# One layer of a hybrid decoder on 8 cores: tokens phase by phase inside each chunk, u two blocks ahead of the recurrence, sigmoid for u, layer norm by whole channels, padded products

**Profiler page.** One profiled execution on the slowest core, in us unless ns is written; L12 is line 12 of the kernel. 1 busy time (PEld: TensorE's weight loads), 2 busy tenths in 40 slices (PEclk: granted clock), 3 DMA queues, 4 the chain that ended last, 5 costly groups with the idle time before them and its releaser, 6 DMA issues.

```text
span 954.6 us, 16954 instructions; the slowest of 8 cores (945.0 to 954.6 us)
## 1 busy us (share of the span) xinstructions
PE 858.5 (90%) x5768; PEld 475.8 (50%) x5768; DVE 576.1 (60%) x892; ACT 393.1 (41%) x838; POOL 164.8 (17%) x230
## 2 busy tenths in 40 slices
PE   5899998888965899999999999999995889899996
PEld 2446665565743565665544444555652334344542
DVE  3578135645501989647578682487751689744568
ACT  2462445444433830442246524456651750111243
POOL 2300102322320010210057000021100000000036
PEclk9899999999986899999999999999997999899998
DMA  9934845767792269695453769557787059673003
GB/s 226 177 61 78 129 83 96 122 92 134 110 151 53 45 119 203 130 243 85 145 133 139 142 175 203 145 137 185 185 163 156 11 168 187 174 131 59 33 23 155
DMA packets 107959, 123.75 MB, mean 130 GB/s; under 512 B 82834, under 2 KB 86034, under 8 KB 101731
## 3 DMA queue, kind: packets, MB, share of 16 engines
q0 software_dynamic: 20944, 59.02, 37.4%
q1 hardware_dynamic: 86932, 63.65, 23.5%
HBM read 154.81 MB, written 28.57 MB: 192 GB/s over the span
## 4 chain that ended last, share of the span: by engine, by line
PE 66%; DMA 10%; DVE 9%; issue 7%; ACT 3%; POOL 2%; SPq 1%; DVEq 0%; ACTq 0%; POOLq 0%
PE ps L315 38%; PE ps L324 17%; DMA c_d<-co 6%; PE ps L402 3%; DVE mT L1209 2%; PE pst L351 2%; DMA u_d<-ur 2%; DMA slab<-wslab 1%; PE ps L686 1%; POOL reps L1344 1%; DVE Sout L1013 1%; PE ps L590 1%; DVE FT L1179 1%; ACT on L829 1%; DVE S L1106 1%
## 5 line engine op out<-in xcount | busy, mean ns | idle before, releaser
L315 PE MATMUL ps<-hA,slab 128*128 128x384 bf16 (+1 forms) x1472 | 246.2, 325 | 20.3 <-ACT sg L818 5.5
L315 PE MATMUL ps<-hB,slab 128*128 128x512 bf16 (+2 forms) x1088 | 234.7, 373 | 18.7 <-DVE Sout L1013 12.9
L315 PEld LDWEIGHTS ps<-hA,slab 128*128 128x128 bf16 x1472 | 142.2, 98 | 117.7 <-issue 33.4
L315 PEld LDWEIGHTS ps<-hB,slab 128*128 128x128 bf16 x1088 | 105.1, 99 | 137.0 <-issue 31.6
L1284 POOL DMA_DIRECT2D slab<-wslab x48 | 26.9, 563 | 407.5 <-PE ps L315 322.2
L1209 DVE SCALAR_TENSOR_TENSOR mT<-gT,ps 128x384 bf16<-128x384 bf16 (+2 forms) x40 | 75.3, 2155 | 5.9 <-PE ps L315 5.9
L402 PE MATMUL ps<-rep,wc 128*128 128x128 bf16 x640 | 48.6, 220 | 12.4 <-POOL reps L1344 7.8
L324 PE MATMUL ps<-slab,x1T 128*128 128x512 bf16 x256 | 58.5, 379 | 0.0
L900 ACT ACTIVATE gT<-ps 128x384 bf16<-128x384 f32 (+2 forms) x40 | 20.7, 521 | 91.4 <-PE ps L315 90.6
L315 PE MATMUL ps<-za,slab 128*128 128x384 bf16 (+2 forms) x320 | 58.3, 342 | 0.0
L1288 POOL TENSOR_SCALAR small<-small 128x1 f32<-128x1 f32 (+3 forms) x51 | 25.0, 491 | 191.5 <-ACT on L829 133.3
(11 more groups left out here) (179 smaller groups left out, 1266.4 us busy)
## 6 DMA issues: line engine op xcount, KB each, us to landing
slab<-wslab POOLq DMA_DIRECT2D x48, 1024.0 KB, 12.2
xt<-x_p SPq DMA_DIRECT2D x16, 512.0 KB, 11.1
S0f<-sgla SPq DMA_DIRECT2D x16, 512.0 KB, 5.9
gss<-Sout SPq DMA_DIRECT2D x16, 512.0 KB, 4.9
y_p<-xt SPq DMA_DIRECT2D x15, 512.0 KB, 2.7
xa<-x_p SPq DMA_DIRECT2D x8, 512.0 KB, 15.3
u_d<-ur SPq DMA_DIRECT2D x16, 256.0 KB, 6.0
c_d<-co SPq DMA_DIRECT2D x16, 256.0 KB, 5.2
```

What stands on the lines that cost most here:

```text
L315: ins = pe.matmul(p[:, 0:n], lhsT=sl[:, k * 512 + off:k * 512 + off + 128], rhs=src[:, k, c0:c0 + n], start=(k == 0), stop=(k == 7))
```

**Starting point.**

| what | value |
|---|---|
| three runs | 962.62 us median, 958.85 to 1022.42 |
| profiled execution: its time, the span of its slowest core | 955.7 us, 954.6 us |
| busy: PE, VectorE, ScalarE, GpSimd | 858.5 us (90%), 576.1 (60%), 393.1 (41%), 164.8 (17%) |
| chain of waits: PE, DMA, VectorE, issue, ScalarE | 66%, 10%, 9%, 7%, 3% |
| line L315 (all feature-major products), 48 matmuls of 384 or 32 of 512 columns back to back | 7.37 us, 7.01 us |
| one of them by its own record, 384 and 512 columns | 327 ns, 385 ns |
| store of one block to `c_d`, issue to landing | 5.2 us median |
| VectorE, `ur` L1124, 512 columns, x16 | 1065 ns each |

**Task.**

```python
h = rmsnorm(x, g_pre)
q, k, v, z_a, r, glu_in, z_b, g_a, g_b = jnp.split(h @ w_in, SPLIT_POINTS, axis=-1)
q = q * (GLA_DK ** -0.5)                      # 4 heads, dk 128, dv 256
log_a = jax.nn.log_sigmoid(r @ w_a_up + b_a_up) / GLA_TAU
o, s_new = gla_chunked(q, k, v, log_a, s0)    # S_t = diag(a_t) S_{t-1} + k_t^T v_t,  o_t = q_t S_t
y_a = (rmsnorm(o, g_gla) * jax.nn.silu(z_a)) @ w_a_out
glu_a, glu_g = jnp.split(glu_in, 2, axis=-1)
u = glu_a * jax.nn.sigmoid(glu_g)
cv, new_buf = causal_dwconv(u, conv_buf, w_dw, b_dw)          # width 31, per channel
cv = jax.nn.silu(layernorm(cv, g_ln, b_ln))                   # over the 1024 channels
y_b = (cv * jax.nn.silu(z_b)) @ w_b_out
x = x + (jax.nn.sigmoid(g_a) * y_a + jax.nn.sigmoid(g_b) * y_b) @ w_o
x = x + jax.nn.sigmoid(x @ w_pg) * (p @ w_pe)
y = rmsnorm(x, g_final)                       # prompt: 8 x 2048 tokens, sample: 128 sequences x 4 tokens
```

**Modification.** Inside each chunk of 128 tokens, the host now hands the tokens over phase by phase (16 tokens of one residue modulo 8, then the next), and puts the prompt's output back in order. The causal mask follows that order; the decay's running sum is still taken in time order, by a strided read of `rT` on PE and a strided read and write of the exponentials on ScalarE. What was reordered with a stride before (u, z_b, and the eviction of `yb`) now moves in runs of 16 elements, and the `yb` product reads `cv` in runs of 16. The glu products of blocks 0 and 1 come ahead of the loop, and step j does those of block j + 2 and the convolution of block j. u is made with a sigmoid instead of 1 + tanh, which drops the factor 2 and GpSimd's doubling of the sample's past. g_b products fill the last steps, and the `stat` sums come ahead of g_b block 6. The layer norm works on whole channels instead of blocks of columns. Products over 17 or 64 rows are padded to 128.

```diff
-S_KQ, S_ZA, S_U = {0: 0, 1: 1, 2: 2, 3: 3}, {2: 4, 6: 5}, {1: 6, 3: 7, 5: 8, 7: 9}
+S_KQ, S_ZA, S_U0, S_U = {0: 0, 1: 1, 2: 2, 3: 3}, {1: 4, 4: 5, 7: 6}, {1: 7}, {3: 8, 6: 9}
...
-    zr = [over(rKD, 1024 * i, f"zr{i}", [128, 512], BF16, 8192) for i in range(4)]
+    zr = [over(rKD, 2176 * i, f"zr{i}", [128, 1088], BF16, 8192) for i in range(3)]
...
-    sg = [over(rT0, 23680 + 1024 * i, f"sg{i}", [128, 512], BF16, 25728) for i in range(2)]
+    SG = [[over(rT0, 23680 + 1024 * i, f"sg{f}{i}", [128, 512], BF16, 25728) for i in range(2)] for f in range(2)]
+    SG[0].append(over(rT0, 60032, "sg02", [128, 512], BF16, 64128))
...
-    kdpad = over(rT0, 64128, "kdpad", [64, 512], BF16, END)
+    kdpad = over(rT0, 64128, "kdpad", [128, 512], BF16, END)
...
+    LT = [over(rT0, 26112 + 4352 * i, f"LT{i}", [128, 1088], F32, 34816) for i in range(2)]
...
-    by_phase = lambda a: a.rearrange("p (n o) -> p o n", o=8)
-    phases = lambda a: a.rearrange("p (o n) -> p o n", o=8)
+    in_chunks = lambda a: a.rearrange("p (j o i) -> p j o i", o=8, i=16)
+    by_chunk = lambda a: a.rearrange("p (o j i) -> p j o i", o=8, i=16)
+    by_time = lambda a: a.rearrange("p (j o i) -> p j i o", o=8, i=16)
...
+    of_chunk = lambda t, hd, j: t[:, 512 * j + 128 * hd:512 * j + 128 * hd + 128]
+    over_chunks = lambda t, hd, c0, m: t[:, 0:4096].rearrange("p (j h t) -> p h j t", h=4, t=128)[:, hd, c0 // 128:(c0 + m) // 128]
+    of_sample = lambda t, hd: t[:, 4096 + 64 * hd:4160 + 64 * hd]
+    split = lambda a: a.rearrange("p (j t) -> p j t", t=128)
...
+            for k in range(8):
+                ins = pe.matmul(p[:, 0:m], lhsT=w(k), rhs=by_chunk(cv[:, k, 0:1024])[:, c0 // 128:(c0 + m) // 128], start=(k == 0), stop=(k == 7))
+            if m < n:
+                for k in range(8):
+                    ins = pe.matmul(p[:, m:n], lhsT=w(k), rhs=cv[:, k, 1024:1088], start=(k == 0), stop=(k == 7))
+            ins.then_inc(*g_yb.up(hf, c, b))
...
-            w = wup[0:17, hd * 128:(hd + 1) * 128]
+            w = wup[:, hd * 128:(hd + 1) * 128]
...
-                ins = pe.matmul(p[:, 0:m], lhsT=w, rhs=rT[0:17, c0:c0 + m], start=True, stop=True)
+                ins = pe.matmul(p[:, 0:m], lhsT=w, rhs=by_time(rT[:, c0:c0 + m]), start=True, stop=True)
                 if m < n:
-                    ins = pe.matmul(p[:, m:n], lhsT=w, rhs=rT[0:17, 1024:1088].rearrange("p (i s) -> p s i", i=4), start=True, stop=True)
+                    ins = pe.matmul(p[:, m:n], lhsT=w, rhs=rT[:, 1024:1088].rearrange("p (i s) -> p s i", i=4), start=True, stop=True)
...
-                pe.wait_ge(*o_sb.ge(c))
+                pe.wait_ge(*e_sb[k].ge(c))
...
-                ins = pe.matmul(pd[hd // 2][:, (hd % 2) * 256:(hd % 2 + 1) * 256], lhsT=kdpad[0:64, hd * 128:(hd + 1) * 128],
-                                rhs=vt_s[0:64, hd * 256:(hd + 1) * 256], start=True, stop=True)
+                ins = pe.matmul(pd[hd // 2][:, (hd % 2) * 256:(hd % 2 + 1) * 256], lhsT=kdpad[:, hd * 128:(hd + 1) * 128],
+                                rhs=vt_s[:, hd * 256:(hd + 1) * 256], start=True, stop=True)
...
+            def glu(j, part):
+                if part == 0 and j % 2 == 0:
+                    pe.wait_ge(*slab_in(hf, f"U{j // 2}"))
+                for b in range(nb):
+                    off = (2 * part + j % 2) * 128
+                    if part == 0:
+                        fm("glu", g_glu, (hf, j, 0), f"U{j // 2}", off, hT, b, a_sg, hf, j, b)
+                    elif b == nb - 1:
+                        fm("glu", g_glu, (hf, j, 1), f"U{j // 2}", off, hT, b, v_uf, hf, j)
+                    else:
+                        fm("glu", g_glu, (hf, j, 1), f"U{j // 2}", off, hT, b, v_u, hf, j, b)
...
+            for c in range(2):
+                glu(c, 0)
+                glu(c, 1)
+                if hf and c in S_U0:
+                    sample_dS(S_U0[c])
+            pe.wait_ge(*v_V.ge(hf, 1, 7))
+            pe.wait_ge(*a_V.ge(hf, 0, 7))
             for j in range(8):
...
                 p = ps.take(pe, "att", hf, j)
                 for hd in range(4):
-                    ins = pe.matmul(p[:, hd * 128:(hd + 1) * 128], lhsT=kt[:, hd, col(j)], rhs=qt[:, hd, col(j)], start=True, stop=True)
+                    ins = pe.matmul(p[:, hd * 128:(hd + 1) * 128], lhsT=of_chunk(kt, hd, j), rhs=of_chunk(qt, hd, j), start=True, stop=True)
...
-                if j % 2 == 0:
-                    pe.wait_ge(*slab_in(hf, f"U{j // 2}"))
-                for b in range(nb):
-                    fm("glu", g_glu, (hf, j, 0), f"U{j // 2}", j % 2 * 128, hT, b, a_sg, hf, j, b)
+                if j < 6:
+                    glu(j + 2, 0)
+                else:
+                    gb(j - 6)
...
-                for b in range(nb):
-                    if b == nb - 1:
-                        fm("glu", g_glu, (hf, j, 1), f"U{j // 2}", (2 + j % 2) * 128, hT, b, v_uf, hf, j)
-                    else:
-                        fm("glu", g_glu, (hf, j, 1), f"U{j // 2}", (2 + j % 2) * 128, hT, b, v_u, hf, j, b)
-                if j >= 2:
-                    conv(hf, j - 2)
+                conv(hf, j)
+                if j < 6:
+                    glu(j + 2, 1)
+                elif j == 7:
+                    gb(2)
...
-            conv(hf, 6)
+            gb(3)
             on_tr(7)
-            gb(2)
-            conv(hf, 7)
-            gb(3)
...
-            for c in (4, 5, 6):
-                gb(c)
+            gb(4)
+            gb(5)
...
+            gb(6)
...
-            pe.wait_ge(*v_z.ge(hf, 7, nb - 1))
+            pe.wait_ge(*v_z.ge(hf, 7))
...
-                    fm("yb", g_yb, (hf, c), f"WB{c // 4}", c % 4 * 128, cv, b, v_yb, hf, c, b)
+                    yb_group(hf, c, b)
...
-                ins = A(out=t[hd % 2][:, 0:1024], in_=Lt[hd][:, 0:1024], func=AF.Exp, scale=scale)
+                ins = A(out=in_chunks(t[hd % 2][:, 0:1024]), in_=Lt[hd][:, 0:1024].rearrange("p (j i o) -> p j o i", i=16, o=8), func=AF.Exp, scale=scale)
...
+                A(out=SG[hf][k % ns][:, 0:n], in_=ps.of("glu", hf, j, 0, b)[:, 0:n], func=AF.Sigmoid).then_inc(*a_sg.up(hf, j, b))
...
-                    A(out=sg[k % 2][:, 0:n], in_=ps.of("glu", hf, j, 0, b)[:, 0:n], func=AF.Tanh, scale=0.5).then_inc(*a_sg.up(hf, j, b))
+                for b in range(nb):
+                    if j < 6:
+                        sg_copy(j + 2, b)
+                    else:
+                        gb(j - 6, b)
...
+                act.wait_ge(*g_o.ge(hf, j))
+                if j >= 2:
+                    act.wait_ge(*g_on.ge(hf, j - 2))
+                for hd in range(4):
+                    A(out=on[j % 2][:, hd * 256:(hd + 1) * 256], in_=ps.of("o", hf, j, hd // 2)[:, (hd % 2) * 256:(hd % 2 + 1) * 256], func=AF.Square,
+                      accum_out=oss(j)[:, hd:hd + 1]).then_inc(*a_so.up(hf, j, hd))
+                cv_copy(j)
...
-                if j >= 2:
-                    cv_copy(j - 2)
-            act.wait_ge(*v_uf.ge(hf, 7))
-            nr = 64 if hf == 0 else 32
-            A(out=uf[:, :, 0:nr], in_=uf[:, :, 0:nr], func=AF.Copy, scale=0.5).then_inc(*a_uf.up(hf))
...
-            def silu_ln(i):
-                c, b = divmod(i, nb)
-                c0, n = BL[hf][b]
-                act.wait_ge(*v_ln2.ge(hf, c, b))
-                A(out=cv[:, c, c0:c0 + n], in_=FT[i % 4][:, 0:n], func=AF.Silu, scale=glnT[:, c:c + 1], bias=blnT[:, c:c + 1]).then_inc(*a_sl.up(hf, c, b))
...
+            def silu_ln(c):
+                nt = HALF + 64 * (hf == 0)
+                act.wait_ge(*v_ln2.ge(hf, c))
+                A(out=cv[:, c, 0:nt], in_=LT[c % 2][:, 0:nt], func=AF.Silu, scale=glnT[:, c:c + 1], bias=blnT[:, c:c + 1]).then_inc(*a_sl.up(hf, c))
...
+            for c in (2, 3, 4, 5):
...
-                ins = A(out=phases(zr[i % 4][:, 0:m]), in_=by_phase(p[:, 0:m]), func=AF.Silu)
-                if m < n:
-                    ins = A(out=zr[i % 4][:, m:n], in_=p[:, m:n], func=AF.Silu)
-                ins.then_inc(*a_zb.up(hf, c, b))
-                if left:
-                    silu_ln(left.pop(0))
+            for c in range(8):
+                for b, (c0, n) in enumerate(BL[hf]):
+                    if c == 7 and b == nb - 1:
+                        silu_ln(7)
+                    act.wait_ge(*g_zb.ge(hf, c, b))
+                    if c >= 3:
+                        act.wait_ge(*v_z.ge(hf, c - 3))
+                    A(out=zr[c % 3][:, c0:c0 + n], in_=ps.of("zb", hf, c, b)[:, 0:n], func=AF.Silu).then_inc(*a_zb.up(hf, c, b))
+                    if c and b == 0:
+                        silu_ln(c - 1)
...
+                    dve.wait_ge(*g_glu.ge(hf, j, 1, b))
+                    if b == 0 and (j >= 2 or hf):
+                        dve.wait_ge(*e_u[(j - 2) % 8].ge(*((hf, j - 2) if j >= 2 else (0, 6 + j))))
+                    p, m = ps.of("glu", hf, j, 1, b), min(n, 1024 - c0)
```

(158 more changed lines are left out.)

176 lines of the change are left out of this document (58 added, 118 removed).

**Forecast.** PE was taken to set the pace nearly everywhere, with 54 us idle in four stretches; 10 + 11 + 8 + 10 + 5 + 1 - 6 = 39 us off 962.6 gave 924 us, between 905 and 948.

**After the run.** Run time went down by 2.8%.

The kernel after took 934.44 us (median of its runs) against 962.04 us; the ratio is 0.9722, with a 95% interval of 0.9687 to 0.9758. It is faster by 2.8%, or 27 us. In a second comparison the same pair gave 0.9700 (0.9665 to 0.9735). Now and then a die runs at a lower clock and its execution takes tens of us longer; the ratios leave those executions out. The profiled execution of the kernel after has a span of 932.4 us.

What follows compares the result with a forecast made beforehand.

Steps and rivals of the forecast that it cites:

- the loop: First half's loop: no GpSimd doubling, three sigmoid buffers and u stored two blocks early take 10 of 16.7 us idle.
- the waits for the convolution: Behind each half's loop: one store and one load, hidden by four g_b blocks; 11 of 18.3 and 8 of 11.7 us.
- the strided read of `rT`: PE's strided reads of rT, counted against the gain as a cost of 2 us.
- yb: yb in both halves: contiguous eviction means VectorE no longer sets the pace; 7 us in the second half, 3 in the first.
- Clock and layer norm: PE's clock comes back in part with shorter waits, 5 us; layer norm by whole channels saves overheads only, 1 us.
- The strongest way to a slower kernel: In yb, PE reads cv in runs of 16 at half speed: 56 us double, about 980 us; slower by over 2%: 0.05.

**Why the direction was right and the gain was smaller than forecast.**

The forecast was 924 us in a range of 905 to 948; 934.44 was measured, so the direction and the range held. The forecast gain was 39 us and the measured one 27 us. That the miss is no larger is partly luck, as errors of the sum had opposite signs: the loop gave 8.6 us more than its term, the waits for the convolution 15.6 us less, and the strided read of `rT` cost 8.3 us more.

**The main cause of the gain.** PE waits less between K and the layer norm's sums, because GpSimd's doubling ahead of each convolution is gone and because u is made two blocks ahead of the recurrence. Without g_b block 6, which only changed its place, this stretch fell by 14.2 us in the first half (227.8 to 209.9 us, less 3.7; 18.6 us by a second execution, with 205.5) and by 9.8 us in the second (195.8 to 182.5, less 3.5). Two changed kernels split it. With the sigmoid alone put into the kernel before, it fell by 9.4 us in the first half, which had GpSimd's doubling ahead of each convolution, and by 0.6 in the second, which had not. With u and the convolution put back to their old steps, the kernel was 1.35% (13 us) slower than the kernel after, with 6.1 us of it in this stretch of the first half and 3.1 in that of the second. What is left of the second half's gain, about 6 us, belongs to the other parts together (the new order of tokens with its shorter evictions, the place of g_b block 6); which of them, no run tells.

**The loop: right, and too small.** The forecast took 10 of 16.7 idle us there for the first half and nothing for the second. From K to the last convolution the first half fell from 196.9 to 180.8 us and the second from 169.3 to 159.6; less g_b block 2, which moved behind it (3.7 and 3.5 us), the first half gained 12.4 us and the second 6.2. PE's waits of 7.8 us for the doubling went with the sigmoid alone; those of 5.5 us for the sigmoid's buffers stayed in that kernel and are gone in the kernel after, which has three of them in the first half, also when u is put back to its old steps. The new wait in the loop is for a load of 32 KB: the convolution waited 9.7 us for `reps` in one execution and 5.9 in another.

**The wait for the convolution: the step that failed.** The forecast took 11 us here in the first half and 8 in the second, because only one store and one load follow the last convolution and four g_b blocks cover them. It named the loads of the sample's states that start at that moment, and still counted on a short wait. From the last convolution to the stat sums the first half took 30.4 us before and 30.2 after (28.4 in a second execution): next to nothing gained. The last store took 20.7 to 24.5 us to land on the eight cores, beside eight loads of the states and one of a weight slab. With these held until `cv` had come back it took 2.8 to 5.1 us, the stretch took 15.7 us, and the kernel fell from 0.9700 to 0.9545 of the kernel before. That one store less stands in the chain helped little, because on seven of the eight cores of the kernel before the wait was already that for one store, of 18.6 to 21.8 us beside the same loads; only on the slowest core, from which the forecast was read, did two stores follow one another (17.3 and 9.7 us). In the second half, with a slab's load but none of the eight beside it, the last store took 6.6 to 9.3 us, and the gain was 3.2 us where 8 were forecast.

**The z products: a cost sized 2 us that was 10.3.** PE reads `rT` with a step of 16 elements to take the running sum in order of time. A group took 0.64 us before and 1.93 after in the first half, 0.53 and 1.82 in the second, and there are eight. With r already in order of time the groups took 0.53 and 0.43 us; with the stride and the old 17 rows they took 2.03 and 1.92. The stride is the cause and the padding is not. The stages with the z products grew by 9.0 us (6.9 by a second execution) in the first half and by 4.8 in the second, of which the four groups of each make 5.2; what the first half has beyond them stays open, as it shrank by only 1.6 us without the padding and its memsets, less than two executions of one kernel differ. The records are plain: 1087 ns for a product of 512 columns read with the stride, 379 ns contiguously. The Trainium skill, on the page "Advanced Engine Details and Errata" under "SBUF Cachelines", says that SBUF has lines of 16 bytes and that at least two hits on a line are needed to absorb the access latency. By that rule a step of 32 bytes pays at every element, and this case's trace agrees (1087 against 379 ns).

**yb: right, sized 10 and measured 7.** VectorE's eviction fell from 2628 to 686 ns per 512 columns, PE has no gap left there, and the two stages fell by 2.6 and 4.5 us, 7 in all. The forecast of 3 for the first half held; that of 7 for the second was the whole of the idle time in its window, which held the start of the g_a stage too, and that stage got no shorter (60.4 us before, 61.4 after, from g_a to w_o).

**Clock and layer norm: 6 forecast, and about 7.7 measured for another reason.** From the stat sums to yb there is a g_b block more, and the stretch still takes 2.2 us less in the first half and only 1.7 us more in the second; with the block's 3.7 and 3.5 us that is 5.9 and 1.8. Of these 7.7 us, 6.2 are PE's waits for the silu of z_b, a term that the forecast did not have (total, times, longest; before, then after, the same on all eight cores):

```profile
PE ps L315 <- ACT zr L884: 8.2, 2, 5.5
...
PE ps L322 <- ACT zr L918: 2.0, 1, 2.0
```

The silu itself is no shorter (576 ns per 512 columns before, 592 after). That g_b block 6 now gives PE work while the layer norm's first steps run is the likely reason; no run has that part alone. The clock, forecast at 5 us, came back little: its mean over the execution was 0.973 and 0.972 on the two dies before (medians of their cores), 0.974 and 0.973 after, and 0.978 and 0.977 in a second execution. In the windows of the two waits it was 0.84 and 0.92 before and 0.79 and 0.90 after.

**The strongest way to a slower kernel did not happen.** It was that PE reads `cv` in runs of 16 at half speed, for 56 us. The product of 512 columns took 379 ns by its record, as contiguous ones do, and 24 matmuls of a channel (8192 columns) took 3.47 us back to back, 0.424 ns per column, as 3.69 us for the 8704 columns of the other products. By the rule of the Trainium skill's page "Advanced Engine Details and Errata", section "SBUF Cachelines", a run of 16 such elements fills two lines and has more than two hits on each, so it should pay nothing, and the trace agrees (379 ns).

**What to carry to other kernels.**

Ask of every wait for a DMA what else is issued at that moment: a shorter chain of stores gained next to nothing here while eight large loads and a slab were released by the same event, and holding them gained 12 to 15 us by one wait. Read such a wait on more than the slowest core, as a median over all stores (5.2 us here) hides the one that PE waits for (about 20 us on seven cores). When an order of elements has to change somewhere, put it where an engine has time, and in runs; a matmul's moving operand read one element at a time took 2.9 times its contiguous time by the records, and four times by the distance in its group (1.82 against 0.43 us for 1024 columns), while runs of 16 elements cost nothing. Small work of another engine ahead of each step of a loop can hold up TensorE every time (7.8 us of waits here, and 9.4 us of the stretch when it went), so fold constants into data that is made anyway.

**What the runs showed of the hardware that was not expected.**

- A moving operand of bf16 read with a step of 32 bytes: 1087 ns per 512 columns by the record against 379 ns, with 128 rows and with 17 rows (1082 ns) alike. Runs of 32 bytes: 379 ns.
- A store of 256 KB took 20.5 to 24.5 us to land, over the cores of two executions of the kernel after, beside eight loads of the sample's states (256 KB each where they land) and one weight slab of 1 MB from another queue. It took 2.8 to 5.1 us with all of these held, and stores beside such a slab and none of the eight loads took 5.8 to 9.3 us.
- Over the eight cores of one execution of the kernel before, the same store took 9.7 us on one and 18.6 to 21.8 us on the others.
- VectorE's product of the sigmoid and PSUM took 1066 ns per 512 columns with a stride of 8 elements on both inputs, and 688 ns with both in order and the output in runs of 16. ScalarE's silu of z_b showed no such cost: 576 ns when it read PSUM with a stride of 8 elements, 592 ns in order.
- Padding a product from 17 to 128 rows did not lengthen it; its group was 0.1 us shorter (1.93 against 2.03 us).
- After PE's wait of 17.1 us ahead of the stat sums they ran at the lower of the clock's two levels, 1.2 GHz: the granted clock was 0.52 in the window from 285 to 291 us, and the first half's sums took 5.2 us against 3.6 where PE had not waited (the kernel with the states' loads held).
